# Recurrent mixer: v's projection in the chain's first two steps, the second head's grams and systems one step later

## The chip, the cores and the metric

The kernel runs on one core of one Trainium2 chip. The metric is the device time in microseconds (us) of one execution of the whole program. Five engines work in it: TensorE (PE in the profile, its weight loads PEld), VectorE (DVE), ScalarE (ACT), GpSimd (POOL) and SyncE (SP), which here only issues DMA transfers. Each engine takes its own instructions in their written order, and engines wait for one another through semaphores.

## The reference, cut to what matters

The program computes two transformer blocks on 512 tokens of width 1024. The change lies in the recurrent mixer of the second block, a bidirectional RWKV-7 layer with 8 heads of width 64:

```python
p = centred_token_shift(p, mu_prev, mu_next)       # per column: p + mu_prev*(prev - p) + mu_next*(next - p)
r, k, v, wl_f, wl_b, al_f, al_b, gl = jnp.split(p, RWKV_SPLITS, axis=-1)
...
def rwkv_step(S, inp):                             # one token, both directions side by side
    r_t, w_t, k_t, v_t, kk_t, a_t = inp
    sa = jnp.einsum('dbhij,dbhj->dbhi', S, -kk_t)
    S = (S * w_t[..., None, :] + sa[..., :, None] * (kk_t * a_t)[..., None, :]
         + v_t[..., :, None] * k_t[..., None, :])
    y = jnp.einsum('dbhij,dbhj->dbhi', S, r_t)
    return S, y
```

`p` is the normalised input times `w_in`; the columns of r, k and v are 512 each. Each head's state S is a 64x64 matrix.

## The kernel before, in words

`rwkv_phase` does not step token by token. It takes the 512 tokens as four chunks of 128 and works on heads in pairs (two heads of 64 make 128 partitions). For a pair it must do two things.

*Preparation* of pair g. Three projections (r, k, v) of 128 columns each; the token shift; the decays (`cums` on TensorE, `decays` on ScalarE); the unit key (`squares`, `root`, `unit`); the columns a and b of the recurrence (`columns`, both directions d = 0, 1); then four grams `gram_n(g, m)`, m = 2e + d for head e and direction d, which VectorE masks into triangular systems (`systems(g, e)`). When all four systems are written (semaphore `ntm` at 4g + 4), SyncE stores their diagonal 16x16 blocks to DRAM and loads them back sorted (`blk`, `M`), GpSimd inverts them (`solve`), and SyncE carries the inverses back into `TT` for the next period. Meanwhile TensorE transposes operands (`job`) and makes further grams (`gram_t`).

*Chain* of pair i. Three levels of block products (`x_mm`, `yz_mm` on TensorE, `take_x`, `take_yz` on VectorE, `mask_b` on GpSimd) widen the inverses to 128x128, and then four steps st = 0 to 3 go through the chunks, forward and backward direction side by side. In a step TensorE does `carried` (state times a, not in step 0), VectorE adds into R, TensorE does `solved` (inverse times R), ScalarE copies the result to `un`, TensorE does `keys`, `states` and `outputs`, and VectorE makes the next state.

The loop `for p in periods` runs over p = -1 to 3. In period p the chain of pair i = p and the preparation of pair g = p + 1 are written out interleaved by hand, separately for each engine. For p = 0, 1, 2 both are there; p = -1 has no chain and p = 3 no preparation.

Projections are dense work that TensorE takes from a list `todo` by `fill(n)`: one entry is one step k of the eight k-steps of a block of 128 columns, three 128x512 matmuls (lines 655 to 657, a product in two parts of 32 bit). Below, such an entry is called a dense block. In a period with both parts the list has 40 entries: two gate blocks (16 entries), then r, k and v with 8 each. Before the change all 40 are served ahead of the chain's steps, by `fill(16)`, then 3, 5, 3, 5, 3 and 5. A finished projection goes from its PSUM bank through ScalarE (`middle`, the shift's middle tap) and VectorE (`neighbours`, two instructions, the outer taps); ScalarE's `higher` and GpSimd's `lower` split the next weights, which lie in one buffer that SyncE's `load` refills after `lower`.

What matters for the order of the work around the change:

- `squares(g)` waits for ScalarE's `square`, which waits for `neighbours` of k, and for the second `decays`.
- `solved(i, 0)` waits for VectorE's `w0` (one direction) and GpSimd's `bt` (the other), both made of the last `yz_mm`.
- `gram_n(g, 2)` goes into the bank of v's projection and waits for v's `neighbours`; `gram_n(g, 3)` goes into k's bank, where `gram_n(g, 0)` was, and waits for the first system.
- `job(g, 0)` goes into the bank of `gram_n(g, 3)` and waits for all four systems (`ntm` at 4g + 4); `job(g, 1)` goes into that of `gram_n(g, 2)`.

```python
gram(bank[(g % 2, 7, 1 - g % 2, g % 2)[m]], B(d), ft[:, g % 2, d, A_], e).then_inc(s.gr_n, 1)   # gram_n
...
if t == 0:                                                                                     # job
    pe.wait_ge(s.ntm, 4 * g + 4)
```

In the profile, L655 is a dense block's first matmul, L3218 `cums`, L3224 `squares`, L3235 `x_mm`, L3247 the second product of `yz_mm`, L3253 `gram_n`, L3310 `job`, L3338 `carried`, L3352 `solved`, L3367 `states`; on ScalarE L3493 is `middle`, L3499 to L3504 `decays`, L3608 `un`; on VectorE L3650 and L3651 are `neighbours`, L3671 `w0`, L3684 the last product of `columns`, L3698 `systems`; on GpSimd L3094 is `lower`, L3107 `mask_b`; on SyncE L3052 is the first store of the systems, L3071 the last load of the inverses.

Of the kernel before, what the change touches and what calls it, by code (L numbers as in the profile page):

```python
# [2874 lines left out]
def rwkv_phase(nc, G, w_in, A, hh, hl, ob_dram, nt_dram, inv_dram, early, gate_cols, gates_dram, logits_back):  # L2875
# [6 lines left out]
    HR, PAIR, LORA = 64, 4, 3  # L2882
    with Phase(nc, "rw", "w_in small set_ spill hi lo proj mid shift th up lwa sg af cum ex sq ssq rnl rn ar bz gr_n ntm nt_out nt_in "
               "nadd kd bona kz rf sub zero inv_out inv_in init x xs yz an ct w0 bt uu un su st rhs rr yy yc gr gm job tok krv "
               "mean cen sqy var rvl rv yn yg gg fin bon bo vb ob_in gs gate_out gate_in chain pchain achain") as ph:
        s = ph.s
# [277 lines left out]
        def _(pe):  # L3164
# [221 lines left out]
            for p in periods:  # L3386
                i, g = stages(p)
# [7 lines left out]
                    x_mm(i, 1)  # L3395
                if g is not None:
                    cums(g, 0)
                fill(3 if g is not None else 2)
                if i is not None:
                    yz_mm(i, 1)  # L3400
                fill(5 if g is not None else 3)
                if g is not None:
                    cums(g, 1)
                if i is not None:
# [4 lines left out]
                    cums(g, 2)  # L3409
                if i is not None:  # L3410
                    yz_mm(i, 2)
                fill(5 if g is not None else 3)
                if g is not None:
                    cums(g, 3)
                if i is not None:
                    for st in range(NT):
                        if st:
                            carried(i, st)
                            if g is not None and st < 3:
                                gram_n(g, 2 * st - 1)  # L3420
                        solved(i, st)
                        keys(i, st)
                        if g is None:
                            fill(2)
                        states(i, st)
                        outputs(i, st)
                        if g is None:
                            fill(1)
                        if g is not None:
                            if st < 2:  # L3430
                                gram_n(g, 2 * st)
                            else:
                                job(g, st - 2)
                elif g is not None:
                    for m in range(4):
                        gram_n(g, m)
                    job(g, 0)
                    job(g, 1)
# [40 lines left out]
        def _(act):  # L3479
# [7 lines left out]
            def middle(q):  # L3487

                act.wait_ge(s.proj, number[q] + 1)
                g = (q - LORA) // 3  # L3490
                if g > 0:
                    act.wait_ge(s.vb, g)
                act.activation(goal(q), bank[number[q] % 2][:, :], ACT.Copy, scale=tap(q, 1)).then_inc(s.mid, 1)  # L3493
# [75 lines left out]
            for p in periods:  # L3569
                i, g = stages(p)  # L3570
                b0 = begun[p + 1]
# [5 lines left out]
                if g is not None:  # L3577
                    q = LORA + 3 * g
                    if i is not None:
                        middle(q)  # L3580
                        higher(b0 + 4)
                    decays(g, 0)
                    if i is not None:
                        middle(q + 1)
                        higher(b0 + 5)
                    else:
                        gate(0)
                        higher(b0 + 2)
                    square(g)
                    decays(g, 1)  # L3590
                    root(g)
                    rates(g)
                    decays(g, 2)
                    if i is not None:
                        middle(q + 2)
                        higher(b0 + 6)
                    else:
                        gate(1)
                        higher(b0 + 3)
                    decays(g, 3)  # L3600
# [3 lines left out]
                if i is not None:  # L3604
                    for st in range(NT):
                        for d in range(2):
                            act.wait_ge(s.uu, 8 * i + 2 * st + d + 1)
                            act.activation(un[:, d, st % 2, :], bank[3 + 2 * d][:, 0:P], ACT.Copy, scale=-1.0).then_inc(s.un, 1)  # L3608
                        if g is None and st == 0:
                            gate(units - 3)  # L3610
                            higher(b0 + 5)
                    act.wait_ge(s.yy, i + 1)
                    if i:
                        act.wait_ge(s.fin, i)
                    act.activation(ysb[:], bank[6][:, :], ACT.Copy).then_inc(s.yc, 1)
# [28 lines left out]
        def _(dve):  # L3644
# [125 lines left out]
            for p in periods:  # L3770
                i, g = stages(p)
# [23 lines left out]
                    scales(g)  # L3795
                if i is not None:
                    carried(i, 1)
                    if g is not None:
                        neighbours(LORA + 3 * g + 2)
                if g is not None:  # L3800
                    systems(g, 0)
                if i is not None:
                    states(i, 1)
                if g is not None:
                    if i is None:
                        systems(g, 1)
                    else:
                        dve.wait_ge(s.gr_n, 4 * g + 3)
                if i is not None:
                    carried(i, 2)  # L3810
                if g is not None:
                    if i is not None:
                        systems(g, 1)
                    keys(g)
                if i is not None:
                    states(i, 2)
                if g is not None:
                    key_columns(g)
                if i is not None:
# [192 lines left out]
```

## Time and profile before

| | |
|---|---|
| median of 3 runs | 2456.04 us (2454.46 to 2462.33) |
| the profiled execution | 2464.16 us, of which the trace's span is 2462.0 us |
| TensorE matmuls | 2204.4 us busy, 90% of the span, 11405 instructions |
| VectorE / ScalarE / GpSimd | 1008.2 / 791.5 / 876.9 us busy (41%, 32%, 36%) |
| mean granted TensorE clock | 0.949 of 2.4 GHz over the span |
| recurrent mixer, period p = 1 | from 1714.57 to 1813.40 us of the span |
| recurrent mixer, period p = 2 | from 1813.40 to 1903.45 us of the span |

Times inside the trace are counted from the span's start. A period is counted here from its first dense block to that of the next. Instructions on one engine can overlap a little, since matmuls are pipelined and their ends are modelled: the distance of two starts tells more than a duration.

### The profile page before, as it was taken

What the parts mean: (1) busy time and instruction counts of PE and PEld (TensorE: products, weight loads), DVE (VectorE), ACT (ScalarE), POOL (GpSimd) and SP (SyncE); (2) the same over time, 40 slices, a digit from 0 to 9 for tenths busy, and PEclk for the clock granted to TensorE, in tenths of its full rate; (3) what the DMA queues carried; (4) which work ended last, traced back from release to release, by engine and by line L of the source; (5) the groups of instructions that cost most, each with busy time, mean ns of one, the idle gap of its engine ahead of it and who ended that gap; (6) DMA issues with size and microseconds to landing.
All of it is one profiled execution on the core that took longest, in us unless ns stands there. A gap on an engine that the chain in (4) does not pass through costs nothing. (4 is left out here: it accounts for less than half of the span.)

```text
span 2462.0 us, 29987 instructions
## 1 busy us (share of the span) xinstructions
PE 2204.4 (90%) x11405; PEld 1693.9 (69%) x11405; DVE 1008.2 (41%) x1671; ACT 791.5 (32%) x1248; POOL 876.9 (36%) x787
## 2 busy tenths in 40 slices
PE   6999898999988988999996997899999988599994
PEld 5888776777876776888885665677877767344441
DVE  4122255667662454223335554335546345311112
ACT  4333242344332434323324443422222143111110
POOL 3433046665662444444421111254354333000001
PEclk9999989999999999999997999898899999699997
DMA  4423032233322443332314312221121243799994
GB/s 146 127 71 93 4 110 71 75 90 96 86 59 77 133 147 105 102 102 85 102 52 82 73 61 65 64 52 27 48 48 27 80 147 131 310 408 422 424 423 172
DMA packets 290326, 307.61 MB, mean 125 GB/s; under 512 B 78384, under 2 KB 248624, under 8 KB 280560
## 3 DMA queue, kind: packets, MB, share of 16 engines
q1 hardware_dynamic: 281464, 274.14, 34.9%
q0 software_dynamic: 5280, 19.18, 2.1%
q10 hardware_dynamic: 3456, 12.58, 1.2%
q8 instruction: 83, 1.36, 0.2%
q14 instruction: 43, 0.35, 0.0%
HBM read 325.67 MB, written 30.51 MB: 145 GB/s over the span
## 5 line engine op out<-in xcount | busy, mean ns | idle before, releaser
L2405 PE MATMUL moe_bank<-ex_wgu,Y 128*64 128x512 f32 x768 | 171.2, 597 | 1.6 <-ACT Y L2452 1.6
L655 PE MATMUL gdn_bank<-hh,gdn_ws 128*128 128x512 f32 x368 | 161.2, 438 | 9.6 <-POOL gdn_ws L885 9.6
L885 POOL TENSOR_TENSOR gdn_ws<-gdn_wr,gdn_ws 128x1024 fp32r<-128x1024 f32 x44 | 105.6, 2404 | 116.8 <-ACT gdn_ws L1179 116.8
L657 PE MATMUL gdn_bank<-hh,gdn_ws 128*128 128x512 f32 x368 | 146.0, 397 | 0.0
L656 PE MATMUL gdn_bank<-hl,gdn_ws 128*128 128x512 f32 x368 | 145.3, 395 | 0.0
L2405 PEld LDWEIGHTS moe_bank<-ex_wgu,Y 128*64 128x64 f32 x768 | 66.2, 138 | 101.1 <-issue 101.1
L2377 POOL DMA_INDIRECT hT<-token_rows,rows x24 | 22.9, 953 | 301.4 <-PE moe_bank L2390 236.5
L2083 DVE TENSOR_TENSOR ff_hes<-hT,ff_hes 128x1024 fp32r<-128x1024 f32 x16 | 23.4, 1460 | 207.5 <-ACT ff_hes L2042 207.5
L3094 POOL TENSOR_TENSOR rw_ws<-rw_wr,rw_ws 128x1024 fp32r<-128x1024 f32 x27 | 64.4, 2387 | 121.6 <-ACT rw_ws L3485 121.6
L655 PE MATMUL rw_bank<-hh,rw_ws 128*128 128x512 f32 x232 | 102.7, 443 | 5.2 <-POOL rw_ws L3094 5.2
L655 PE MATMUL ff_bank<-ff_wds,ff_hes 128*128 128x512 f32 x256 | 99.7, 390 | 1.8 <-DVE Y L2099 1.8
L656 PE MATMUL ff_bank<-ff_wds,ff_hes 128*128 128x512 f32 x256 | 99.6, 389 | 0.0
L657 PE MATMUL ff_bank<-ff_wds,ff_hes 128*128 128x512 f32 x256 | 99.6, 389 | 0.0
L1968 POOL TENSOR_TENSOR ff_wds<-ff_wd,ff_wds 128x2048 fp32r<-128x2048 f32 x16 | 73.6, 4601 | 62.9 <-ACT ff_wds L2026 62.9
L404 POOL TENSOR_TENSOR att_wqk<-Y,att_wqk 128x1024 fp32r<-128x1024 f32 x24 | 57.4, 2393 | 105.5 <-ACT att_wqk L510 105.5
L2428 PE MATMUL moe_bank<-ex_wd,hT 128*64 128x512 f32 x384 | 87.7, 597 | 6.5 <-DVE hT L2497 6.4
L2103 DVE TENSOR_TENSOR Y<-Y,ff_bank 128x512 f32<-128x512 f32 x120 | 78.5, 684 | 36.7 <-PE ff_bank L657 36.7
L657 PE MATMUL rw_bank<-hh,rw_ws 128*128 128x512 f32 x232 | 92.1, 397 | 0.0
L656 PE MATMUL rw_bank<-hl,rw_ws 128*128 128x512 f32 x232 | 92.1, 397 | 0.0
L655 PEld LDWEIGHTS gdn_bank<-hh,gdn_ws 128*128 128x128 f32 x368 | 70.6, 192 | 24.1 <-POOL gdn_ws L885 12.8
L655 PE MATMUL att_bank<-att_hh,att_wqk 128*128 128x512 f32 x192 | 78.6, 410 | 9.4 <-DVE att_hl L571 8.3
L1179 ACT ACTIVATE gdn_ws<-gdn_wr 128x1024 fp32r<-128x1024 f32 x44 | 46.4, 1055 | 112.2 <-PE gdn_bank L657 85.6
(578 smaller groups left out, 5772.6 us busy)
## 6 DMA issues: line engine op xcount, KB each, us to landing
ex_wgu<-in_w_gate_e SPq DMA_DIRECT2D x48, 1024.0 KB, 15.9
ex_wgu<-in_w_up_e SPq DMA_DIRECT2D x48, 1024.0 KB, 21.6
ex_wd<-in_w_down_e SPq DMA_DIRECT2D x48, 1024.0 KB, 20.7
Y<-in_w_in SPq DMA_DIRECT2D x48, 512.0 KB, 3.9
gdn_wr<-in_w_in SPq DMA_DIRECT2D x44, 512.0 KB, 4.2
wu<-in_w_ff SPq DMA_DIRECT2D x16, 1024.0 KB, 11.2
ff_wd<-in_w_ff SPq DMA_DIRECT2D x16, 1024.0 KB
rw_wr<-in_w_in SPq DMA_DIRECT2D x27, 512.0 KB
```

The lines of the kernel that those rows point to most:

```text
L404: pool.tensor_tensor(wqk[:, n % 2, 1], wr[:, r % 2], wqk[:, n % 2, 0], ALU.subtract).then_inc(s.lo, 1)
L655: pe.matmul(bank, left(0, l), right(0, r), start=(start and n == 0), stop=False)
L656: pe.matmul(bank, left(0, l), right(1, r), start=False, stop=False)
L657: ins = pe.matmul(bank, left(1, l), right(0, r), start=False, stop=(stop and n == len(pairs) - 1))
L885: pool.tensor_tensor(ws[:, r % 2, 1], raw[r], ws[:, r % 2, 0], ALU.subtract).then_inc(s.lo, 1)
L1179: act.activation(ws[:, r % 2, 0], raw[r], ACT.Copy).then_inc(s.hi, 1)
L1968: pool.tensor_tensor(wds[:, j, 1], wd[:], wds[:, j, 0], ALU.subtract).then_inc(s.down_l, 1)
L2083: dve.tensor_tensor(hes[:, j, 1], he, hes[:, j, 0], ALU.subtract).then_inc(s.he_l, 1)
L2103: dve.tensor_tensor(y, y, bank[4 + o % 4][:, :], ALU.add).then_inc(s.added, 1)
L2405: ins = pe.matmul(bank[2 + j][half, :], hgT[:, j, k, half], w[:, e, k], start=(k == 0), stop=(k == KT - 1))
L2428: ins = pe.matmul(bank[5 + half][r, :], heT[:, j, f, r], wd[:, b, e, f, half * 512:(half + 1) * 512], start=(f == 0), stop=(f == 1))
L3094: pool.tensor_tensor(ws[:, q % 2, 1], raw[q] if q < 2 else wr[:], ws[:, q % 2, 0], ALU.subtract).then_inc(s.lo, 1)
```

## The change

The list of dense blocks stays as it is; the places where it is served move. In a period with both parts, 3 instead of 5 blocks are served ahead of the second `cums`, none instead of 5 ahead of the fourth, and `fill(2)` stands in each chain step before `states`, and again after `outputs`; with 40 entries the list runs out after seven more blocks, at the end of step 1, so v's last block stands there. v's `middle` and the `higher` behind it move on ScalarE from before the last `decays` to behind step 1's `un` copies; v's `neighbours` move on VectorE behind step 1's `states`. `gram_n(g, 2)` and `gram_n(g, 3)` both move behind step 2's `outputs`, directly ahead of `job(g, 0)`, and `systems(g, 1)` behind step 2's `states` on VectorE. The computation is unchanged.

```diff
--- before.py
+++ after.py
@@ -3395,10 +3395,11 @@
                     x_mm(i, 1)
                 if g is not None:
                     cums(g, 0)
+                both = i is not None and g is not None
                 fill(3 if g is not None else 2)
                 if i is not None:
                     yz_mm(i, 1)
-                fill(5 if g is not None else 3)
+                fill(3 if both else 5 if g is not None else 3)
                 if g is not None:
                     cums(g, 1)
                 if i is not None:
@@ -3409,28 +3410,30 @@
                     cums(g, 2)
                 if i is not None:
                     yz_mm(i, 2)
-                fill(5 if g is not None else 3)
+                fill(0 if both else 5 if g is not None else 3)
                 if g is not None:
                     cums(g, 3)
                 if i is not None:
                     for st in range(NT):
                         if st:
                             carried(i, st)
-                            if g is not None and st < 3:
-                                gram_n(g, 2 * st - 1)
+                            if g is not None and st == 1:
+                                gram_n(g, 1)
                         solved(i, st)
                         keys(i, st)
-                        if g is None:
-                            fill(2)
+                        fill(2)
                         states(i, st)
                         outputs(i, st)
-                        if g is None:
-                            fill(1)
-                        if g is not None:
-                            if st < 2:
-                                gram_n(g, 2 * st)
-                            else:
-                                job(g, st - 2)
+                        fill(2 if both else 1)
+                        if both:
+                            if st == 0:
+                                gram_n(g, 0)
+                            elif st == 2:
+                                gram_n(g, 2)
+                                gram_n(g, 3)
+                                job(g, 0)
+                            elif st == 3:
+                                job(g, 1)
                 elif g is not None:
                     for m in range(4):
                         gram_n(g, m)
@@ -3591,10 +3594,7 @@
                     root(g)
                     rates(g)
                     decays(g, 2)
-                    if i is not None:
-                        middle(q + 2)
-                        higher(b0 + 6)
-                    else:
+                    if i is None:
                         gate(1)
                         higher(b0 + 3)
                     decays(g, 3)
@@ -3606,6 +3606,9 @@
                         for d in range(2):
                             act.wait_ge(s.uu, 8 * i + 2 * st + d + 1)
                             act.activation(un[:, d, st % 2, :], bank[3 + 2 * d][:, 0:P], ACT.Copy, scale=-1.0).then_inc(s.un, 1)
+                        if g is not None and st == 1:
+                            middle(q + 2)
+                            higher(b0 + 6)
                         if g is None and st == 0:
                             gate(units - 3)
                             higher(b0 + 5)
@@ -3795,25 +3798,22 @@
                     scales(g)
                 if i is not None:
                     carried(i, 1)
-                    if g is not None:
-                        neighbours(LORA + 3 * g + 2)
                 if g is not None:
                     systems(g, 0)
                 if i is not None:
                     states(i, 1)
-                if g is not None:
-                    if i is None:
-                        systems(g, 1)
-                    else:
-                        dve.wait_ge(s.gr_n, 4 * g + 3)
+                    if g is not None:
+                        neighbours(LORA + 3 * g + 2)
+                elif g is not None:
+                    systems(g, 1)
                 if i is not None:
                     carried(i, 2)
                 if g is not None:
-                    if i is not None:
-                        systems(g, 1)
                     keys(g)
                 if i is not None:
                     states(i, 2)
+                    if g is not None:
+                        systems(g, 1)
                 if g is not None:
                     key_columns(g)
                 if i is not None:
```

## Rows read from the trace of the kernel before

**Rows 1.** Busy time by stretch: from:to, length, PE, PEld, DVE, ACT, POOL busy (count), granted clock, DMA share, GB/s.

```profile
1714.57:1813.40 98.83, 93.70 (x616) 78.52 (x614) 51.33 (x81) 24.03 (x44) 44.77 (x52) 0.90 0.17 41
1813.40:1903.45 90.05, 84.46 (x616) 70.76 (x614) 49.96 (x81) 24.04 (x44) 43.78 (x52) 1.00 0.18 44
1666.71:1696.61 29.90, 27.25 (x155) 22.51 (x153) 19.09 (x36) 3.97 (x12) 7.16 (x5) 0.71 0.13 28
1764.74:1795.44 30.70, 28.73 (x155) 23.75 (x153) 19.06 (x36) 3.97 (x12) 7.23 (x5) 0.67 0.13 27
1863.33:1885.48 22.15, 19.50 (x154) 15.99 (x152) 17.61 (x36) 3.96 (x13) 4.72 (x3) 1.00 0.16 34
...
1674.00:1691.00 17.00, 17.00 (x75) 14.44 (x75) 8.37 (x19) 1.11 (x4) 0.00 (x0) 0.50 0.07 7
...
1769.60:1790.10 20.50, 20.50 (x88) 17.27 (x87) 11.07 (x27) 1.11 (x4) 0.00 (x0) 0.50 0.15 31
```

**Rows 2.** Timeline of PE, period p = 2: start, length, operation, [idle before, what ended it].

```profile
1846.09 0.48 PE L655 MATMUL rw_bank<-hh,rw_ws 128*128 128x512 f32 x1
...
1849.60 1.05 PE L3218 MATMUL rw_bank<-rw_cm,Y 128*128 128x128 f32 x8
...
1852.19 0.48 PE L655 MATMUL rw_bank<-hh,rw_ws 128*128 128x512 f32 x1
...
1854.36 1.02 PE L3224 MATMUL rw_bank<-rw_sq,const 128*128 128x512 f32 x2
1856.25 1.13 PE L3218 MATMUL rw_bank<-rw_cm,Y 128*128 128x128 f32 x8 [0.87 <-ACT rw_rn L3512]
...
1863.33 1.00 PE L3352 MATMUL rw_bank<-rw_RV,rw_TT 128*128 128x64 f32 x8
...
1865.05 0.71 PE L3367 MATMUL rw_bank<-rw_un,obT 128*128 128x128 f32 x4 [0.21 <-ACT rw_un L3608]
...
1867.49 1.13 PE L3253 MATMUL rw_bank<-hT,rw_TT 64*128 64x128 f32 x8 [1.14 <-DVE rw_TT L3684]
...
1869.93 1.13 PE L3253 MATMUL rw_bank<-hT,rw_TT 64*128 64x128 f32 x8 [0.68 <-DVE rw_TT L3684]
...
1877.16 1.10 PE L3352 MATMUL rw_bank<-rw_R,rw_TT 128*128 128x64 f32 x8
...
1880.53 0.66 PE L3310 MATMUL rw_bank<-const,rw_TT 128*128 128x128 f32 x4
...
1881.79 1.10 PE L3352 MATMUL rw_bank<-rw_R,rw_TT 128*128 128x64 f32 x8 [0.16 <-DVE rw_R L3731]
```

**Rows 3.** Timeline of ACT, the same period.

```profile
1849.80 0.69 ACT L3493 ACTIVATE rw_rkv<-rw_bank,rw_mu 128x512 f32<-128x512 f32 x1 [8.00 <-PE rw_bank L657]
...
1853.20 0.16 ACT L3504 ACTIVATE rw_emid<-rw_bank 128x4 f32<-128x4 f32 x1
```

**Rows 4.** Timeline of DVE, the same period.

```profile
1850.52 0.75 DVE L3650 SCALAR_TENSOR_TENSOR rw_rkv<-rw_bank,rw_mu,rw_rkv 128x511 f32<-128x511 f32 x1 [1.41 <-ACT rw_rkv L3493]
...
1860.36 1.07 DVE L3671 TENSOR_TENSOR rw_TT<-rw_TT,const 128x512 f32<-128x512 f32 x1
...
1864.50 2.84 DVE L3684 TENSOR_TENSOR rw_TT<-oaT,rw_Kz 128x512 f32<-128x512 f32 x1
...
1877.27 0.69 DVE L3698 TENSOR_TENSOR X<-rw_bank,const 128x512 f32<-128x512 f32 x1 [0.15 <-PE rw_bank L3253]
```

**Rows 5.** Timeline of POOL, the same period.

```profile
1859.08 3.51 POOL L3107 TENSOR_TENSOR rw_TT<-rw_TT,const 128x512 f32<-128x512 f32 x2 [5.17 <-DVE rw_TT L3668]
1864.35 2.44 POOL L3094 TENSOR_TENSOR rw_ws<-rw_wr,rw_ws 128x1024 fp32r<-128x1024 f32 x1 [1.77 <-ACT rw_ws L3485]
```

**Rows 6.** Timeline of SP's DMA issues, and PE's first `x_mm` of the next period.

```profile
1877.99 3.77 SPq L3052 DMA_DIRECT2D diagonal_blocks<-X  x8
...
1906.57 4.01 SPq L3071 DMA_DIRECT2D rw_TT<-inverse_blocks  x8
...
1914.47 1.95 PE L3235 MATMUL rw_bank<-rw_TT,X 128*128 128x128 f32 x16
```

## Prediction, made before the changed kernel was run

> **What bounds the kernel now.** I read the busy time and granted clock by stretch first, then TensorE's timeline, then the other engines' timelines around each wait. The chain of waits that ends the kernel lies in the last phase and says nothing of this one; what counts here is whether TensorE, which takes its instructions in order, is late in the recurrent mixer. The change acts in the three periods that have both a chain and a preparation. Two of them, of which the first pair of rows shows one of each kind, last 98.83 and 90.05 us with nearly the same number of matmuls, TensorE busy for about 94% of either [rows 1]. So TensorE's order bounds the period: an idle gap there, or slower matmuls, is time. The difference of 8.78 us is the clock. The stretch from the chain's first solve to its end takes 29.90, 30.70 and 22.15 us in the three periods, at a mean granted clock of 0.71, 0.67 and 1.00; in the first two it contains about 17.0 and 20.5 us at 0.50, which is the 1.2 GHz level [rows 1]. Both falls come at the turn from step 0 to step 1, among the first two grams (64 rows each) and the waits ahead of them; in the third period the same order, with waits of 1.14 and 0.68 us [rows 2], stayed at 2.4 GHz. The low level thus cost 7.75 + 8.55 = 16.3 us of this execution. I work the change out in the third period, where the clock is constant, and then treat the clock as an item of its own.
>
> **The dense blocks taken out ahead of the chain: no gain, 0.5 us lost.** A block is one step k of a projection, three 128x512 matmuls. Five blocks lie between 1846.09 and 1849.60, so 0.69 us each when running on, and the first after other work is some 0.1 us longer [rows 2]. Two leave the place before `cums(g, 1)`, five the place before `cums(g, 3)`: 7 blocks, 4.8 us. But blocks are served from one list, r, k, v, eight each. Before, the first five-block place finishes k, and ScalarE takes k at 1849.80 [rows 3]. After it, k is short of two blocks; these run only in the next three-block place, behind `cums(g, 1)` and the third level's `x_mm`, which take 1852.19 - 1849.60 = 2.59 us [rows 2]. k ends later by -1.37 + 2.59 + 1.48 = 2.70 us. Behind k stand ScalarE's `middle` and `higher`, VectorE's `neighbours`, ScalarE's `square` and the second half of `decays(g, 1)`: from 1849.80 to 1853.36, 3.56 us [rows 3], which `cums`, `x_mm` and three blocks used to cover. `squares(g)` waits for both ends, so it starts at 1853.36 + 2.70 + 0.04 = 1856.10 instead of 1854.36 [rows 2]: 1.74 us later. TensorE has run out of work at 1852.99, so a gap of 3.1 us opens where there was none. Everything behind `squares` in this thread moves by 1.74: `root`, `cums(g, 2)`, the last `yz_mm`, then VectorE's second w0, done at 1861.43, and GpSimd's masks for the other direction, done at 1862.59 [rows 4, 5]. These now end at 1863.17 and 1864.33. The solve of step 0 waited for neither at 1863.33 [rows 2]; its second direction now starts at 1864.33, half of its 1.0 us from its end, so it ends at 1864.83, 0.5 us late. The 3.4 us of blocks gone from before `cums(g, 3)` are an idle gap and no gain.
>
> **The blocks put into the chain.** Step 0: two blocks between `keys` and `states` cost 1.48 us, less the 0.21 us that `states` waited anyway: +1.3. Two more ahead of `gram_n(g, 0)` cost 1.48 and cover the waits of the first two grams, 1.14 and 0.68 us [rows 2]: -0.3. Those waits came from VectorE's product that took 2.84 us where its like take 0.69, while GpSimd's `lower` ran from 1864.35 [rows 4, 5]; that `lower` is now issued in step 1, so the grams' operand is ready at about 1866.9 and nothing new waits. Step 1: two blocks, +1.5. Its `gram_n(g, 2)`, 1.1 us, leaves and v's last block, 0.8 us, comes: -0.3. So `carried(i, 2)` starts 0.5 + 1.3 - 0.3 + 1.5 - 0.3 = 2.7 us late, at about 1878.1.
>
> **The wait that v brings into the chain, +1.0 us.** v's last matmul ends at about the same time. Then `middle(q + 2)` (0.69) and the two halves of `neighbours` (1.5; the k block's has these sizes [rows 3, 4]) must run, and VectorE has `neighbours(v)` queued ahead of `carried(i, 2)`. R for step 2 comes at about 1880.7 although its own product is there at 1878.5: 2 us of wait on TensorE, of which 1.1 is paid for by `gram_n(g, 3)`, which has left this place. The solve of step 2 starts 3.6 us late instead of at 1877.16 [rows 2].
>
> **The second head's grams and systems, +3.0 us.** Both grams (2 x 1.1 us) now run back to back after step 2's outputs. `job(g, 0)` goes into the bank of the second and waits until `systems(g, 1)` has read it: 0.69 us on VectorE [rows 4] and two hand-overs, 0.8 us. Before, it started without a wait at 1880.53 [rows 2]. Behind it `carried(i, 3)` is queued, and on VectorE `key_columns` now runs ahead of R's last sum; solve 3, which followed at 1881.79 after a wait of 0.16, pays another 0.3. The sum of one period is 3.6 + 3.0 + 0.3 = 6.9 us, with nothing behind that gives it back: TensorE is busy to the period's end.
>
> **What is late next.** The systems are done at 1887.0 instead of 1877.96, when SyncE's stores began [rows 6]: 9 us, against 6.9 on TensorE. The inverse's last load, issued from 1906.57 for 4.01 us, with 2 us to its landing, has some 2 us of room before 1914.47 [rows 6]; the 2.1 us by which it slips relative to TensorE use it up and cost about nothing (0 to 0.3). The weight load that waits for the moved `lower` is issued at about 1882 and is off SyncE's queue before the stores. ScalarE's `higher` lies between two of its `un` copies with 2 us to spare.
>
> **The clock.** Its price is bounded from both sides: -16.3 us if no chain falls to 1.2 GHz any more, +8.55 if the third period falls as well [rows 1]. For a gain speak the seven dense blocks in steps 0 and 1, where both falls began. Against it: the new gap of 3.1 us ahead of `squares`, the longest in the period; the gap of 2 us in step 2, which has no blocks; and then the two 64-row grams, the wait, a transpose and another wait in a row, sparser than what lay before either fall. I take no change: falls come at other places and cost about the same.
>
> The Trainium skill, page "TensorE: Matmul & The Clock Gate", section "What's actually happening", says that the slow level is the default and activity releases it; the section "Why this matters for your kernels" warns against idle gaps between bursts of matmuls. The first rule speaks for the blocks in the chain and would give the second rival below, 2460; the second rule speaks against this change, for the third, 2486. The third period's chain, at 1.00 with its gaps, shows that small gaps alone do not always bring the fall.
>
> **The sum.** 3 x 6.9 = 20.7, say 20.5 us, since at the low level a part of step 2's wait lies beside longer matmuls. On the profiled execution's 2464.16 us (span 2462.0) that gives 2484.7. It lies 8.1 us above the median of 2456.04, as much as one low stretch; I carry the difference over and predict 2456 + 20.5, some 2476 us.
>
> **The rivals.**
> (a) *Forecast: the waits cost 6.9 us a period and the clock is as now.* 2476 us, chance 0.60. Within it the waits may be 5 to 8 us a period (2471 to 2480).
> (b) *The clock is held.* The dense blocks keep all three chains at 2.4 GHz, the waits stay: 2456 + 20.5 - 16.3 = 2460, not to be told from no change. Chance 0.14. If unprofiled runs fall once less than this one, the return is only 8 and this rival comes out at 2468.
> (c) *The clock also falls in the third chain, or in the gap ahead of `squares`.* 2476 + 8.55 and some 1 to 2 for slower `yz_mm`: 2486. For it speak the longer gaps; against it, that dense work lies on both sides of the first. Chance 0.18.
> (d) *The other side: the blocks are pure filling.* The chain's idle time, 0.21 + 1.14 + 0.68 + 0.16 [rows 2], is filled, none opens elsewhere, and the clock holds: 3 x -2.2 - 16.3 = -23, 2433 us. It decides for "faster" as soon as the new waits stay under (16.3 - 7.4) / 3 = 3.0 us a period; against it stands k's end, only one block ahead of `squares`. Chance 0.08.
> That the change does not do what it says can be left out: the moved blocks are in the instruction order itself.
>
> **How the numbers follow.** What a measurement here can tell from no change is 0.3%, 7.4 us. (a) and (c) are slower: 0.78; (b) is the same: 0.14; (d) is faster: 0.08. The range leaves out (d) and a part of both ends: 2458 to 2487. The likeliest case's own range is 2469 to 2482.
>
> **What would show it.** In each of the three periods: an idle gap of about 3.1 us ahead of `squares`, ended by ScalarE's exponential or square; a solve of step 0 that starts when VectorE or GpSimd releases it; a wait of about 2 us ahead of step 2's solve, ended by VectorE's sum, with `neighbours` just before; 0.8 us ahead of `job(g, 0)`. The period at constant 2.4 GHz should be about 97 us instead of 90.05. The prediction is wrong if these gaps are missing, or if the three chains run at 1.00 throughout and the two periods at the low level come out near the third.

## The result, and the profile after

The changed kernel took 2488.64 us (median of 3 runs, 2485.26 to 2497.59) against 2456.04 before. Timed in rounds against before on the same chip, the ratio is 1.0103 [1.0063, 1.0143], some 25 us slower; 2476 us had been forecast, a ratio of 1.0081; the median lies 1.6 us above the forecast range's end, the ratio's 2481 inside it. Four more runs of the same kernel, on another occasion, gave 1.0124 [1.0075, 1.0173]. The kernel before itself came out at medians of 2462.0 to 2462.5 in those later comparisons (19 to 24 runs each), so from here on ratios are compared and not medians.

Busy time by stretch, after, with the columns of [rows 1]: the three periods with chain and preparation and the last one, then five of their stretches at 1.2 GHz (clock 0.50).

```profile
1614.54:1724.26 109.72, 96.83 (x616) 80.94 (x614) 49.65 (x81) 24.53 (x44) 48.05 (x56) 0.88 0.16 38
1724.26:1823.00 98.74, 87.85 (x617) 73.42 (x615) 49.10 (x81) 24.46 (x44) 40.20 (x50) 0.97 0.16 39
1823.00:1932.56 109.56, 96.85 (x616) 80.61 (x614) 49.64 (x81) 24.53 (x44) 47.17 (x55) 0.88 0.16 38
1932.56:2006.28 73.72, 68.30 (x392) 55.74 (x390) 23.02 (x40) 11.92 (x22) 23.38 (x14) 0.95 0.27 75
1662.80:1666.20 3.40, 3.40 (x17) 3.40 (x18) 0.00 (x0) 2.91 (x5) 0.00 (x0) 0.50 0.47 137
1686.65:1707.13 20.48, 19.08 (x90) 15.83 (x92) 8.40 (x16) 2.74 (x7) 6.08 (x6) 0.50 0.18 39
1768.57:1775.40 6.83, 5.96 (x29) 5.93 (x28) 1.78 (x3) 3.81 (x6) 1.34 (x1) 0.50 0.27 77
...
1870.97:1874.38 3.41, 3.20 (x15) 3.23 (x16) 0.00 (x0) 3.19 (x6) 0.00 (x0) 0.50 0.52 144
1894.86:1915.34 20.48, 18.91 (x88) 15.66 (x90) 8.58 (x17) 2.74 (x7) 6.13 (x5) 0.50 0.18 39
```

Before, the three periods were 102.47, 98.83 and 90.05 us long; now 109.72, 98.74 and 109.56. The middle one has only 6.8 us at the low level; without that stretch it would take about 95.3 us (98.74 less half of 6.83, an estimate), where 97 had been forecast at 2.4 GHz. The profiled execution's span grew from 2462.0 to 2495.8 us, by 33.8: 26.7 in these three periods, 2.4 in the last (which now has a low stretch too), 4.7 ahead of and behind them. TensorE's matmul count is the same, 11405. A profiled execution need not be a typical one: this is the longest of its three, and below that of "higher late" is the shortest of its five, that of "gap at the turn" the second longest of its ten.

Timeline of TensorE in the middle period (it begins at 1724.26).

```profile
1767.54 1.10 PE L3224 MATMUL rw_bank<-rw_sq,const 128*128 128x512 f32 x2 [3.04 <-ACT rw_emid L3507]
1769.50 2.05 PE L3218 MATMUL rw_bank<-rw_cm,Y 128*128 128x128 f32 x8 [0.87 <-ACT rw_rn L3515]
1771.34 3.62 PE L3247 MATMUL rw_bank<-rw_TT,X 128*128 128x128 f32 x16
...
1776.47 0.66 PE L3352 MATMUL rw_bank<-rw_RV,rw_TT 128*128 128x64 f32 x4 [0.35 <-DVE rw_TT L3674]
1777.59 0.66 PE L3352 MATMUL rw_bank<-rw_RV,rw_TT 128*128 128x64 f32 x4 [0.46 <-POOL rw_TT L3107]
...
1793.74 1.10 PE L3352 MATMUL rw_bank<-rw_R,rw_TT 128*128 128x64 f32 x8 [2.10 <-DVE rw_R L3734]
1797.10 2.05 PE L3253 MATMUL rw_bank<-hT,rw_TT 64*128 64x128 f32 x16
1799.93 0.66 PE L3310 MATMUL rw_bank<-const,rw_TT 128*128 128x128 f32 x4 [0.78 <-DVE X L3701]
1801.34 1.10 PE L3352 MATMUL rw_bank<-rw_R,rw_TT 128*128 128x64 f32 x8 [0.30 <-DVE rw_R L3734]
```

Every gap forecast stands there with its releaser: 3.04 us ahead of `squares`, the split solve of step 0, 2.10 us ahead of step 2's solve, 0.78 ahead of `job(g, 0)`, 0.30 ahead of solve 3. None of the first, third or fourth is in [rows 2]. They repeat: here are TensorE's waits from 1614 to 2007 us, the three periods and the last (engine, what waited, releaser: us in total, times, longest).

```profile
PE rw_bank L3224 <- ACT rw_emid L3507: 9.1, 3, 3.0
...
PE rw_bank L3352 <- DVE rw_R L3734: 6.9, 6, 2.1
PE rw_bank L3235 <- DMA rw_TT<-inverse_blocks: 4.2, 2, 2.8
...
PE rw_bank L3310 <- DVE X L3701: 2.4, 3, 0.8
```

The 2.10 us come about as said: v's `neighbours` stand right ahead of R's sum. Timelines of ScalarE (`middle` of k, then of v), VectorE and GpSimd, the same period.

```profile
1763.83 0.69 ACT L3496 ACTIVATE rw_rkv<-rw_bank,rw_mu 128x512 f32<-128x512 f32 x1 [10.72 <-PE rw_bank L657]
...
1791.23 0.69 ACT L3496 ACTIVATE rw_rkv<-rw_bank,rw_mu 128x512 f32<-128x512 f32 x1 [4.33 <-PE rw_bank L657]
```
```profile
1791.95 0.75 DVE L3653 SCALAR_TENSOR_TENSOR rw_rkv<-rw_bank,rw_mu,rw_rkv 128x511 f32<-128x511 f32 x1 [1.95 <-ACT rw_rkv L3496]
1792.74 0.75 DVE L3654 SCALAR_TENSOR_TENSOR rw_rkv<-rw_bank,rw_mu,rw_rkv 128x511 f32<-128x511 f32 x1
1793.41 0.48 DVE L3734 TENSOR_TENSOR rw_R<-rw_bank,rw_RV 128x128 f32<-128x128 f32 x2
1793.80 2.64 DVE L3705 TENSOR_TENSOR rw_kd<-rw_kd,rw_rkv 128x512 f32<-128x512 f32 x2
```
```profile
1792.94 2.35 POOL L3094 TENSOR_TENSOR rw_ws<-rw_wr,rw_ws 128x1024 fp32r<-128x1024 f32 x1 [15.41 <-ACT rw_ws L3488]
```

The moved `lower` now lies beside `keys` on VectorE (2.64 us), and TensorE does not wait for it in this period.

### The profile page after: what moved, and what is told of

Its sections match the earlier page's. It is cut to its first block and busy times, and to the rows that moved or that the text cites. A ratio compares the mean times of both kernels' runs of the same rounds, so it can differ in the third digit from the quotient of the medians.

```text
span 2495.8 us, 29984 instructions
## 1 busy us (share of the span) xinstructions
PE 2218.8 (89%) x11405; PEld 1705.2 (68%) x11405; DVE 1004.3 (40%) x1671; ACT 792.7 (32%) x1248; POOL 876.4 (35%) x787
## 5 line engine op out<-in xcount | busy, mean ns | idle before, releaser
L2103 DVE TENSOR_TENSOR Y<-Y,ff_bank 128x512 f32<-128x512 f32 x120 | 78.4, 683 | 36.7 <-PE ff_bank L657 36.7
```

What stands on the lines that cost most here:

```text
L2103: dve.tensor_tensor(y, y, bank[4 + o % 4][:, :], ALU.add).then_inc(s.added, 1)
```

## The experiments

Two sums are used to read the profiled executions. "Low" is the time in the three periods with TensorE granted 1.2 GHz; "rest" is their length less half of that, an estimate of what they would take at 2.4 GHz (a little too small, since idle time inside a low stretch is not doubled). Ratios are with 95% intervals and stand for all runs of a kernel; the three sums are of one execution each.

| kernel | ratio to before | three periods, us | low, us | rest, us |
|---|---|---|---|---|
| before | 1 | 291.4 | 41.0 | 270.9 |
| after | 1.0103 [1.0063, 1.0143] | 318.0 | 61.3 | 287.4 |
| after again | 1.0124 [1.0075, 1.0173] | 314.4 | 54.6 | 287.1 |
| k in time | 1.0001 [0.9981, 1.0021] | 286.7 | 17.0 | 278.2 |
| v behind the sum | 1.0081 [1.0052, 1.0110] | 307.6 | 47.9 | 283.6 |
| carried first | 1.0121 [1.0082, 1.0159] | 320.5 | 78.4 | 281.3 |
| all three | 1.0009 [0.9993, 1.0025] | 284.2 | 10.2 | 279.1 |
| higher late | 0.9930 [0.9904, 0.9957] | 269.8 | 6.8 | 266.4 |
| light | 0.9941 [0.9921, 0.9962] | 269.1 | 6.8 | 265.7 |
| k late alone | 1.0015 [0.9998, 1.0033] | 290.0 | 27.4 | 276.3 |
| grams late alone | 1.0037 [1.0013, 1.0061] | 289.9 | 27.2 | 276.3 |
| gap at the turn | 1.0007 [0.9980, 1.0035] | 293.6 | 51.2 | 268.0 |
| five in step 0 | 0.9951 [0.9931, 0.9970] | 278.1 | 13.6 | 271.3 |

### Mending the changed kernel, one wait at a time

**k in time.** From after; k's blocks are back ahead of the second `cums`, five blocks stay in the chain.

```diff
-                fill(3 if both else 5 if g is not None else 3)
+                fill(5 if g is not None else 3)
```

> The five blocks ahead of the second cums are back, so k is finished where it was before; five blocks instead of seven then lie in the chain. If the waits are the cause: no gap of 3 us ahead of squares, the solve of step 0 about 1.2 us earlier than in the kernel before, the wait for v in step 2 about 1.0 us instead of 2.1, the wait ahead of job still 0.8; at a constant clock a period is 2.5 us longer than in the kernel before instead of 6.9, so some 13 us of the 20.7 come back: 2463, and a few us less where the low clock around squares goes with the gap. If the gap and k's place are not the cause (the clock alone decides), the time stays within 5 us of the changed kernel's, 2480 to 2490.

Measured 1.0001: all of the loss came back, twice what the waits had promised. Busy time by stretch, its three periods:

```profile
1612.08:1710.92 98.84, 91.07 (x617) 75.90 (x615) 48.81 (x81) 24.31 (x44) 48.34 (x57) 0.93 0.18 43
1710.92:1803.23 92.31, 85.06 (x617) 70.77 (x615) 48.65 (x81) 24.37 (x44) 39.83 (x50) 1.00 0.17 42
1803.23:1898.75 95.52, 86.96 (x616) 72.24 (x614) 48.65 (x81) 24.37 (x44) 43.84 (x53) 0.98 0.18 42
```

The gap ahead of `squares` is gone, and since v ends earlier, the wait ahead of step 2's solve falls from 2.10 to 0.75 us. That is the part from waits: rest 287.4 to 278.2, some 9 us. The other part is the clock: low 61.3 to 17.0 us, of which about half is lost time. Over all runs the mean granted clock is 0.952, against 0.945 and 0.941 in after's two sets.

**v behind the sum.** From after; on VectorE v's `neighbours` stand behind R's sum for step 2.

```diff
                     states(i, 1)
-                    if g is not None:
-                        neighbours(LORA + 3 * g + 2)
...
                     carried(i, 2)
+                    if g is not None:
+                        neighbours(LORA + 3 * g + 2)
```

> The changed kernel with v's two neighbours instructions on VectorE behind the sum for step 2 instead of ahead of it. If the wait for v is a cause: the gap of 2.1 us ahead of the solve of step 2 is gone and nothing takes its place, since the second head's grams need v only after step 2: 2 us a period, 6 us in all, 2475 to 2480. If TensorE would have waited there for something else anyway, or the clock decides, the time stays within 3 us of the changed kernel's.

Measured 1.0081, by the middle values 5 us back from 1.0103, about what was expected; but the intervals overlap, so the times alone do not show the gain. In the profiled execution the rest is 3.8 us shorter. The 2.1 us gap is gone in all three periods, but the wait ahead of `job(g, 0)` grew from 0.8 to 1.7 us. Waits of TensorE in it:

```profile
PE rw_bank L3310 <- DVE X L3701: 5.0, 3, 1.7
```

**carried first.** From after; R's products for step 3 ahead of the two grams, its sum ahead of `systems(g, 1)`, and `job(g, 0)` behind solve 3.

```diff
-                        if st:
+                        if st and not (both and st == 3):
                             carried(i, st)
...
+                        if both and st == 3:
+                            job(g, 0)
                         states(i, st)
...
+                                carried(i, 3)
                                 gram_n(g, 2)
                                 gram_n(g, 3)
-                                job(g, 0)
...
                     states(i, 2)
+                    carried(i, 3)
...
-                if i is not None:
-                    carried(i, 3)
```

> The changed kernel with step 3's carried ahead of the two late grams on TensorE and its sum ahead of the systems on VectorE, and the first job between step 3's solve and outputs. If the wait of job and what is queued behind it are a cause: the gaps of 0.8 and 0.3 us are gone, the solve of step 3 comes 1.8 us earlier and the job fills the 0.46 us ahead of the outputs: 2.2 us a period, 6.6 us in all, 2475 to 2480. If it is the clock: no change, or a gain only where the low level at the chain's end goes as well (up to 8 us a period).

A miss: 1.0121, no gain to be seen, though the intervals are too wide to exclude the 6.6 us expected. The waits at the chain's end did go, and the rest fell by 6.1 us as expected. But the 2.1 us gap ahead of step 2's solve, still there, was followed by 20.5 us at 1.2 GHz in all three chains instead of two; low rose by 17 us, of which about half is lost time, and that takes the 6 us away again in this execution. Whether it holds for all its runs is open: the mean granted clock over them, 0.945, is not below that of after's two sets (0.945 and 0.941).

**all three.** The three edits together.

> The three edits together. By the waits a period at a constant clock is then as long as in the kernel before (-0.1 us): all of the loss comes back. What is left between this kernel and the one before is the clock, with five dense blocks inside the chain instead of ahead of it. If dense blocks there hold the 2.4 GHz level: up to 16 us faster than before, 2440. If they do not: 2456, the same as before. If the waits are not the cause, it stays above 2475.

1.0009: hardly other than the first alone. No gap of 0.5 us or more is left in the chain behind its first solve, and low is 10.2 us. But a wait has come forward that was hidden: the first `x_mm` of each next period now stands still until the inverses have landed. Waits of TensorE over its three periods and the start of the fourth, and two rows of SyncE's timeline.

```profile
PE rw_bank L3235 <- DMA rw_TT<-inverse_blocks: 12.2, 4, 3.5
```
```profile
1779.46 4.78 SPq L3052 DMA_DIRECT2D diagonal_blocks<-X  x8
...
1809.02 4.02 SPq L3071 DMA_DIRECT2D rw_TT<-inverse_blocks  x8
```

The stores of the systems begin 74.7 us into the period that starts at 1704.79, against 64.6 in [rows 6]: 10.1 us later, while the period, 95.5 us, is only 5.5 us longer than the 90.05 of [rows 1]. The difference of 4.6 uses up the 2 us of slack and leaves a wait of some 3 us.

### Parts of the change alone, put into the kernel before

**higher late.** From before; only ScalarE's `higher`, and with it the issue of GpSimd's `lower`, moves behind step 1's `un` copies. No block is moved.

```diff
                         middle(q + 2)
-                        higher(b0 + 6)
...
+                        if g is not None and st == 1:
+                            higher(b0 + 6)
```

> The kernel before with one edit of the change alone: the higher of the next period's first weights goes behind step 1's un copies, so that GpSimd's lower no longer runs beside VectorE's columns. If that lower is what makes the 2.84 us product and the waits of 1.14 and 0.68 us ahead of the first two grams: both gone, 1.8 us a period earlier, of which the same lower, now beside step 1's states, may take back 0.9; 3 to 5 us in all, and up to 16 more where the low clock at that place goes with the waits: 2440 to 2453 against 2456. If the waits come from elsewhere: no change.

0.9930, 17 us faster than before: the best kernel of the study. Timeline of VectorE and of GpSimd at the turn from step 0 to step 1, its second period.

```profile
1750.82 0.68 DVE L3685 TENSOR_TENSOR rw_TT<-oaT,rw_Kz 128x512 f32<-128x512 f32 x1
...
1757.48 0.35 DVE L3742 SCALAR_TENSOR_TENSOR rw_S<-rw_St,rw_sc,const 128x128 f32<-128x128 f32 x1
1758.07 2.13 DVE L3742 SCALAR_TENSOR_TENSOR rw_S<-rw_St,rw_sc,const 128x128 f32<-128x128 f32 x1
```
```profile
1757.59 2.45 POOL L3094 TENSOR_TENSOR rw_ws<-rw_wr,rw_ws 128x1024 fp32r<-128x1024 f32 x1 [8.69 <-ACT rw_ws L3485]
```

The product that took 2.84 us in [rows 4] takes 0.68 once `lower` is not beside it. The collision has moved to a `states` instruction, 2.13 us where the one before it took 0.35, and that costs TensorE a wait of 0.16. The waits of 1.14 and 0.68 us ahead of the first grams are gone, and no chain falls to 1.2 GHz. Busy time by stretch:

```profile
1606.71:1697.91 91.20, 86.13 (x616) 72.26 (x614) 49.69 (x81) 24.25 (x44) 48.12 (x56) 0.98 0.19 45
1697.91:1788.04 90.13, 85.86 (x616) 72.21 (x614) 49.75 (x81) 24.25 (x44) 43.45 (x53) 0.98 0.19 45
1788.04:1876.52 88.48, 84.42 (x616) 70.77 (x614) 49.68 (x81) 24.25 (x44) 44.13 (x53) 1.00 0.19 46
```

**gap at the turn.** The same kernel, with one wait more: `gram_n(g, 0)` also waits for the operand of the other direction. It puts the gap back (1.82 us) and nothing else; `lower` stays late.

```diff
                         if g is not None:
+                            if st == 0:
+                                pe.wait_ge(s.bz, 2 * g + 2)
```

> The faster kernel with the late higher, to which a wait of TensorE is added: the first gram waits for the columns of both directions. This puts an idle gap of some 1.8 us back at the turn from step 0 to step 1, with GpSimd's lower still elsewhere. If gaps at this place bring the low clock: 1.7 us a period of waits, 5 us in all, and several us more by a lower mean granted clock, ratio 0.997 to 1.000 against the kernel before. If only lower itself matters, not the gap: 5 us over the kernel with the late higher, ratio 0.995, at an unchanged mean clock.

1.0007: 19 us lost by three gaps of 1.82 us. Timeline of TensorE in the second period, then busy time of the low stretches:

```profile
1762.95 1.46 PE L3253 MATMUL rw_bank<-hT,rw_TT 64*128 64x128 f32 x8 [1.82 <-DVE rw_TT L3687]
1765.49 2.07 PE L3253 MATMUL rw_bank<-hT,rw_TT 64*128 64x128 f32 x8
1767.49 1.97 PE L3352 MATMUL rw_bank<-rw_R,rw_TT 128*128 128x64 f32 x8
```
```profile
1671.50:1678.33 6.83, 6.83 (x32) 5.99 (x30) 4.37 (x8) 1.50 (x3) 1.40 (x1) 0.50 0.00 0
1763.60:1784.08 20.48, 20.48 (x89) 17.43 (x87) 11.02 (x22) 2.05 (x5) 2.34 (x1) 0.50 0.15 32
1862.60:1883.08 20.48, 20.48 (x88) 17.32 (x87) 11.12 (x22) 2.05 (x5) 2.34 (x1) 0.50 0.15 32
```

The waits account for 5 us, the clock for the rest: each gap is followed by 6.8 to 20.5 us at half speed. The mean granted clock is lower over all its runs too, 0.946 against 0.953 in "higher late". So the gap brings the low stretches back while `lower` stays away; it is the gap, not `lower` as such, that cost the kernel before its low stretches.

**light.** From before; `middle` and `higher` behind step 0's `un` copies, and two of v's blocks ahead of `gram_n(g, 0)`.

```diff
-                fill(5 if g is not None else 3)
+                fill((3 if i is not None else 5) if g is not None else 3)
...
+                            if st == 0:
+                                fill(2)
                             if st < 2:
                                 gram_n(g, 2 * st)
...
-                    if i is not None:
-                        middle(q + 2)
-                        higher(b0 + 6)
-                    else:
+                    if i is None:
...
+                        if g is not None and st == 0:
+                            middle(q + 2)
+                            higher(b0 + 6)
```

> The kernel before with only two of v's blocks moved into step 0, ahead of the first gram, and v's middle and the next higher behind step 0's un copies; the grams and systems stay where they were. By the waits: the two blocks lie where 1.14 + 0.68 us were idle, v is ready before its grams, nothing is queued behind it, and the solve of step 0 comes 1.2 us earlier: 1.7 us a period, 5 us in all. If a dense block at the turn from step 0 to step 1 holds the clock, the mean granted clock rises and up to 16 us more come: 2435 to 2451 against 2456. If moving blocks into the chain costs time whatever the place, it is slower than before.

0.9941, not to be told from "higher late" (0.9930), where no block moved. Two dense blocks in the chain neither cost nor gain anything that shows here.

**five in step 0.** The last kernel with `fill(0)` ahead of the fourth `cums` and `fill(5)` ahead of `gram_n(g, 0)`.

> The light kernel with all five of v's last blocks ahead of the first gram instead of two; none is left ahead of the fourth cums. By the waits: step 0's solve is held by GpSimd's mask all the same, so the three further blocks lengthen the chain by their 2.05 us a period and leave an idle gap where they were: 6 us over the light kernel, ratio 0.996 to 0.997. If dense blocks in the chain pay by the clock: as fast as the light kernel or faster, ratio 0.994 or less.

0.9951, 2.5 us over "light" by the middle values, with intervals that overlap; 6 us had been expected from the waits, and the profiled execution's rest is 5.6 us longer. TensorE now reaches step 0 early and waits 1.1 us for `w0` and 0.46 for the masks, much as in after. Behind these gaps come small matmuls and then five dense blocks, and no chain fell.

**k late alone.** From before; two of k's blocks move from ahead of the second `cums` to ahead of the fourth.

```diff
-                fill(5 if g is not None else 3)
+                fill((3 if i is not None else 5) if g is not None else 3)
...
-                fill(5 if g is not None else 3)
+                fill((7 if i is not None else 5) if g is not None else 3)
```

> The kernel before with two of k's dense blocks moved from ahead of the second cums to ahead of the fourth, the list unchanged; the chain, the grams and the systems as before. This is the gap ahead of squares by itself. By the waits: a gap of 3.0 us ahead of squares, 3.1 us a period, 9 us in all, ratio 1.004. If the gap also brings the low clock: some 4 to 8 us more, a lower mean granted clock, ratio 1.006 to 1.008. If k's place costs nothing by itself: ratio 1.000.

1.0015, a smaller loss than expected, with an interval that holds no change. The gap ahead of `squares` is 3.0 us in all three periods, as in after. But in its second period `lower` runs from 1769.67 to 1772.02, and both last products of `columns` (1768.46 and 1773.21) lie outside it and take 0.68 us each; the first grams wait 0.66 us instead of 1.14 and 0.68. The long low stretches of before are gone, two short ones a period (3.4 to 6.8 us behind the gap, 3.4 us in the chain) take their place. So this edit opens one gap and narrows another, and its ratio is not the price of the gap ahead of `squares` alone.

**grams late alone.** From before; grams 2 and 3 behind step 2's outputs, `systems(g, 1)` behind step 2's `states`.

```diff
-                            if g is not None and st < 3:
-                                gram_n(g, 2 * st - 1)
+                            if g is not None and st == 1:
+                                gram_n(g, 1)
...
+                            elif st == 2:
+                                gram_n(g, 2)
+                                gram_n(g, 3)
+                                job(g, 0)
...
```

> The kernel before with the second part of the change alone: the second head's grams behind step 2's outputs, its systems behind step 2's states; no dense block moves. By the waits: 0.8 us ahead of the first job and 0.3 us in step 3, 1.1 us a period, and the systems 3.7 us later, which the room of the inverse's load just holds: 3 to 5 us in all, ratio 1.001 to 1.002. If the late grams are the larger part of the loss, or if they bring the low clock to the chain's end in all three periods: ratio 1.005 or more.

1.0037, some 9 us, where 1.001 to 1.002 had been expected. The waits of 0.8 ahead of `job(g, 0)` and 0.3 ahead of solve 3 are as in after. What had not been counted is the inverse: its landing stops TensorE in each of the next periods. Timeline of TensorE, the first `x_mm` of its second period:

```profile
1719.82 2.05 PE L3235 MATMUL rw_bank<-rw_TT,X 128*128 128x128 f32 x16 [1.76 <-DMA rw_TT<-inverse_blocks]
```

It is 1.29 and 1.50 us in the two periods that follow; in before there is one such wait, of 3.5 us, in the first period alone.

**after again.** The changed kernel, unchanged, to see its own spread.

> The changed kernel once more, beside the two variants below: the same ratio as in its first measurement, 1.006 to 1.014, with gaps of 3.0, 2.1 and 0.8 us in each of the three periods whatever the clock does.

1.0124, the same gaps of 3.0, 2.1 and 0.8 us. The low stretches are elsewhere in part: 10.2, 0 and 20.5 us in its three chains, where the first execution had 20.5, 0 and 20.5.

## Why the prediction was right, and which of its terms were off

The sign and the mechanism were right: TensorE's order bounds the period, and the new waits lengthen it. That the sum came out near the measured time is in part luck: the waits cost less than forecast, and the clock, put at nothing, cost more. Against the period at constant clock [rows 2], counted from the period's start, the middle period after lies late by:

| point | before, us | after, us | late by | forecast |
|---|---|---|---|---|
| `squares` starts | 40.96 | 43.28 | 2.32 | 1.74 |
| solve 0 ends | 50.93 | 53.99 | 3.06 | 0.5 |
| solve 2 starts | 63.76 | 69.48 | 5.72 | 3.6 |
| `job(g, 0)` starts | 67.13 | 75.67 | 8.54 | 6.6 |
| solve 3 starts | 68.39 | 77.08 | 8.69 | 6.9 |
| the period ends | 90.05 | 98.74 | 8.69 | 6.9 |

- **Blocks out of the opening.** The step that failed is "no gain, 0.5 us lost": it is 3.06. A part of 0.6 is there at `squares` already, most of it from k, which ends 3.17 us late by ScalarE's `middle` (1763.83) and not 2.70. The rest follows the gap ahead of `squares`: 1.0 us behind it the clock falls, and `cums` takes 2.05 us instead of 1.13 [rows 2] and `yz_mm` 3.62 instead of 1.95, on the way to `w0`. "k in time", which has neither, ends solve 0 0.64 us earlier than before. Rival (c) named this price, 1 to 2 us; the forecast left it out.
- **Blocks and v's wait in the chain.** From solve 0 to solve 2 the loss is 2.66 us; 1.3 - 0.3 + 1.5 - 0.3 + 1.0 = 3.2 had been summed up. Right to about half a microsecond.
- **The second head's grams and the job.** 2.82 and 0.15 us against 3.0 and 0.3. Right.
- **What is late next.** Put at 0 to 0.3 us; after shows 1.35 in its third period, "grams late alone" 1.3 to 1.8 in each. The working was sound (the systems slip further than TensorE), but its 2 us of slack were already nearly used by the 2.1 us reckoned, and any wait that is taken off TensorE brings it forward, up to 3 us in "all three". The term is mis-sized.
- **The clock.** "No change" was the value taken. The rest went up by 16.5 us (5.5 a period, for 6.9 forecast); low went up by 20 us in one profiled execution and by 14 in the other, which is 10 and 7 us. So, by these sums, the waits cost some 4 us less than the 20.5 summed up, and the clock made up for it and more. Rival (c) is nearer the truth than (a) in this one respect: the gap ahead of `squares` brings a low stretch in every period, but short. The chains themselves fell in two of three periods as before, only at another place.
- **Rival (b), the blocks hold the clock**, falls in the form given: "higher late" has none in its chain and no chain of it fell; after has seven, and two did. Over these runs the low stretches go with where TensorE stands idle (below).
- **Rival (d)** had its gain within the change, but elsewhere than it said: the move of `higher`, priced at nothing but covered waits, is worth 17 us alone. The other parts together cost the difference, 0.9930 to 1.0103 or 1.0124, some 43 to 48 us. They do not add up by themselves ("k in time" takes back 25, "k late alone" costs 4), because each also moves the gaps from which the clock falls.

## What to carry to other kernels

When the engine that bounds a stretch takes its work in order, follow each consumer of a served list, not only the count: here k came to stand two blocks too late in a list, and since its consumer lies behind a chain of two other engines, TensorE stood idle for 3 us ahead of it. Weigh an idle gap by what comes behind it: here 1 to 2 us in a run of small matmuls mostly cost more clock than 3 us ahead of dense ones. Run each part of a mixed change alone; here the part that looked like an accessory held the only gain that showed.

## What was not expected of the hardware

**Where the clock falls.** In 13 profiled executions, one of each kernel and a second of after, each with three chains, the stretches at 1.2 GHz inside a chain follow its idle gaps behind the first solve (the wait of 0.46 us in the last outputs, which all but "carried first" and "all three" have, and the 0.3 ahead of solve 3 left out):

| longest gap in the chain, us | kernels | low in the three chains, us |
|---|---|---|
| up to 0.2 | higher late, light, five in step 0 | 0, 0, 0 in each |
| up to 0.2 | all three | 0, 3.4, 3.4 |
| 0.66 | k late alone | 3.4, 3.4, 3.4 |
| 0.8 | k in time | 10.2, 0, 0 |
| 1.14 | before; grams late alone | 17.1, 20.5, 0; 6.8, 17.1, 0 |
| 1.66 | v behind the sum | 10.2, 10.2, 6.8 |
| 1.82 | gap at the turn | 6.8, 20.5, 20.5 |
| 2.10 | after; again; carried first | 20.5, 0, 20.5; 10.2, 0, 20.5; 20.5, 20.5, 20.5 |

Each begins inside such a gap or up to 2 us behind its end, where small matmuls follow (64-row grams, 64-column solves), and it lasts although TensorE can be busy throughout (20.48 of 20.48 us in "gap at the turn"). The two of 3.4 us in "all three" follow the waits of 1.1 and 0.47 us ahead of its first solve, with dense blocks behind them. The 3.04 us gap ahead of `squares`, with 128-row products and dense blocks behind it, brought 3.4 to 6.8 us each. Why the same gap is followed by a fall in one period and not in the next stays open; only for the gap of 1.82 us does an experiment show that the gap itself brings the fall, for the others it is the order in time. The Trainium skill, page "TensorE: Matmul & The Clock Gate", section "Why this matters for your kernels", warns against idle gaps between bursts of matmuls. The trace agrees that falls follow gaps, and goes further: most of the gaps here, down to 1.14 us in the kernel before, are shorter than those that the section speaks of.

**One instruction behind another's.** The VectorE instructions that ran beside `lower` took 2.84 us for 0.68 [rows 4], 2.13 for 0.35, and 2.64 for a pair that takes 1.28 in other places of the trace. They ended 0.55, 0.16 and 1.15 us behind `lower`, 0.1 to 0.2 us less than each takes alone. All have two operands in SBUF. The Trainium skill, page "SBUF — State Buffer", section "SBUF: two separate sides", says that VectorE and GpSimd share one pair of ports as an exclusive lock, for which a VectorE instruction with two operands in SBUF waits until a GpSimd instruction that started first has ended. The trace agrees: `lower` started first each time, and they look like a wait for its end and then the instruction at its own speed.
